# Output tiles of the first layer in steps 5 to 12, x slots in order of use, and most weight casts moved from the first layer to the conv front stage

### What is the reference?

```python
for i in range(DEPTH):                                   # DEPTH = 4
    kind, j = i % N_MIXERS, i // N_MIXERS
    h = rmsnorm(x, norm_g[i])
    if kind == 0:
        p = h @ pool_in_w[j]                             # (B,T,2E), E = 2048
        u, z = p[..., :D_INNER], p[..., D_INNER:]
        y, st = pool_mixer(u, pool_hist[j], offset, pool_w[j], pool_scale[j])   # windows 2, 4, 8, 16
        out = (y * jax.nn.silu(z)) @ pool_out_w[j]
    elif kind == 1:
        p = h @ conv_in_w[j]                             # (B,T,3E)
        a, gl, z = ...
        y, st = conv_mixer(a * jax.nn.sigmoid(gl), ...)  # depthwise width 31, LayerNorm, silu
        out = (y * jax.nn.silu(z)) @ conv_out_w[j]
    else:
        u, v, z = ...
        y, st = sgu_mixer(u, v, ...)                     # 128-position chunks, lower-triangular
        out = (y * jax.nn.silu(z)) @ sgu_out_w[j]
    x = x + out
return rmsnorm(x, final_g)
```

### What was edited?

- First layer: the output tiles stand in steps 5 to 12 instead of 5, 6, 7, 8, 10, 11, 13 and 14, and the order of the channel tiles and the norms' steps are fitted to it. In the last layer's last group they take the steps of the other groups.
- `plan_x` gives out the slots for x of the first layer in order of use instead of norm by norm.
- Casts: 6 instead of 32 in the first layer (groups 6 and 7), 4 instead of 2 in each round of the conv front (60 instead of 30); the order of `CASTS` follows.
- Conv: the first ten loads of `yd` are issued in steps 2, 3, 4 and 9 of the passage instead of one a step from 9 on; the z tiles of the last group are spread over more steps of the back; the `sv` weights are loaded one by one as their slots come free.
- The last norm sums its squares on TensorE (`DIRECT`) instead of on VectorE; a few raw weight loads at the start are issued in steps 0 to 3 instead of ahead of step 0.

```diff
-CASTS = ([("tp", i) for i in range(4)] + [("cz", i) for i in range(8)] + [("co", m) for m in range(8)]
+CASTS = ([("tp", i) for i in range(16)] + [("cz", i) for i in range(8)] + [("co", m) for m in range(8)]
          + [("sv", i) for i in range(8)] + [("suz", i) for i in range(4)]
-         + [("tp", i) for i in range(4, 16)] + [("suz", i) for i in range(4, 16)] + [("so", m) for m in range(8)]
+         + [("suz", i) for i in range(4, 16)] + [("so", m) for m in range(8)]
...
-SV_AT = [("B", 2), ("B", 3), ("B", 4), ("B", 7), ("R", 116), ("R", 48), ("A", 8), ("A", 9)]
+SV_AT = [("B", 2), ("B", 3), ("R", 116), ("B", 7), ("B", 4), ("R", 48), ("A", 8), ("A", 9)]
...
-            p = (3, 4, 5, 6, 7, 8, 9, 10) if g == MIX else (5, 6, 7, 8, 10, 11, 13, 14)
+            p = (3, 4, 5, 6, 7, 8, 9, 10) if g == MIX else (5, 6, 7, 8, 9, 10, 11, 12)
...
-SPREAD0 = (0, 4, 1, 5, 2, 8, 12, 9, 13, 6, 10, 14, 3, 11, 15, 7)
+SPREAD0 = (0, 4, 1, 5, 2, 8, 12, 9, 13, 10, 14, 11, 15, 6, 3, 7)
...
-DIRECT = (("n", 0), ("n", 1))
+DIRECT = (("n", 0), ("n", 1), ("o", 3, 8))
...
 def plan_x():
...
-    for i, nid in enumerate([("n", 0)] + NORMS):
-        for k in range(8):
+    def use_of(nid, k):
+        return -1 if nid == ("n", 0) else SQ_STEP[nid, k] - (0 if nid[0] == "n" else 1)
+    order = [(i, nid, k) for i, nid in enumerate([("n", 0)] + NORMS) for k in range(8)]
+    first = [t for t in order if t[1][0] == "n" or t[1][1] == 0]
+    order = sorted(first, key=lambda t: (use_of(t[1], t[2]), t[0], t[2])) + order[len(first):]
+    for i, nid, k in order:
+        if True:
...
-        at[n0 + (e - 20 if e < 36 else e - 8)].append((e // 16, e % 16))
+        at[n0 + (e - 20 if e < 36 else e - 8 if e < 120 else 112 + (e - 120) * 29 // 23)].append((e // 16, e % 16))
...
 def pool_weights0(self, pool, n, st):
...
-            if 3 <= g <= 6:
-                self.cast(pool)
+        if 6 <= g < MIX and ct in (0, 5, 10):
+            self.cast(pool)
...
 def pool_conv_front(self, pool, st):
...
-        if ct < 15 and i in (2, 6):
+        if ct < 15 and i in (1, 3, 5, 7):
             self.cast(pool)
...
 def pool_conv_back(self, pool, n, st):
...
-            if ct == 6:
-                pool.wait_ge(self.z_acc, 1, MIX, 15)
-                for i in range(6):
+            if ct == 5:
+                pool.wait_ge(self.z_acc, 1, MIX, 5)
+                for i in range(3):
                     self.load_cast(pool, SV_AT[i], ("sv", i))
-            if ct == 9:
+            if ct == 11:
                 pool.wait_ge(self.gate, 1, MIX, 7)
                 for i in range(6, 8):
                     self.load_cast(pool, SV_AT[i], ("sv", i))
+            for i, last in {9: ((3, 11),), 11: ((4, 13),), 13: ((5, 15),)}.get(ct, ()):
+                pool.wait_ge(self.z_acc, 1, MIX, last)
+                self.load_cast(pool, SV_AT[i], ("sv", i))
...
 def sp_conv_back(self, sp, n, st):
...
-            if 9 <= k < 19:
-                self.sp_load_y(sp, k - 9)
+            for i in {2: (0, 1, 2), 3: (3, 4), 4: (7, 8, 9), 9: (5, 6)}.get(k, ()):
+                self.sp_load_y(sp, i)
```

More of the change, by code:

```diff
@@ L208, in out_tiles @@
             return [(2, 8, ct - 1)] if 1 <= ct <= 8 else []
-        p = (4, 6, 7, 9, 10, 12, 13, 15) if g == MIX else PULLS
+        p = PULLS
         return [(3, g - 1, p.index(ct))] if ct in p else []
@@ L280 @@
 NORMS = []
-DIRECT = (("n", 0), ("n", 1))
-ONES_DIRECT = {("L0", 0, 0): (0, 1, 2), ("L0", 0, 1): (3, 4, 5), ("L0", 0, 2): (6, 7)}
+DIRECT = (("n", 0), ("n", 1), ("o", 3, 8))
+ONES_DIRECT = {("L0", 0, 0): [(("n", 1), k) for k in (0, 1, 2)], ("L0", 0, 1): [(("n", 1), k) for k in (3, 4, 5)],
+               ("L0", 0, 2): [(("n", 1), k) for k in (6, 7)]}
 SQ_FIRST = [(("n", 1), k) for k in range(3)]
@@ L295, in plan_norm @@
         SQ_AT_STEP[n].append((nid, k))
+        if nid in DIRECT and nid != ("n", 1):
+            ONES_DIRECT.setdefault(STEPS[min(n + 1, ones)], []).append((nid, k))
         if nid not in DIRECT:
@@ L317, in plan_norms @@
     todo.append((L(1, 4), ("n", 2), [L(1, 4 + k // 2) for k in range(8)], L(0, 10), [L(0, 11)] * 4 + [L(1, 8)] * 4))
-    todo.append((L(2, 4), ("n", 3), [L(2, c) for c in (4, 4, 5, 5, 6, 7, 8, 8)], L(2, 11), [L(2, 12)] * 4 + [L(2, 13)] * 4))
-    todo.append((L(3, 6), ("n", 4), [L(3, c) for c in (6, 6, 7, 7, 8, 9, 10, 10)], L(3, 12), [L(3, 13)] * 4 + [L(3, 14)] * 4))
+    todo.append((L(2, 4), ("n", 3), [L(2, c) for c in (4, 4, 5, 5, 6, 7, 8, 8)], L(2, 10), [L(2, 10)] * 4 + [L(2, 11)] * 4))
+    todo.append((L(3, 4), ("n", 4), [L(3, c) for c in (4, 4, 5, 5, 6, 7, 7, 8)], L(3, 10), [L(3, 10)] * 4 + [L(3, 11)] * 4))
     for g in range(4, MIX):
@@ L324, in plan_norms @@
             sq = [AT["EN", k + 1] for k in range(8)]
-            todo.append((sq[0], ("o", 3, 8), sq, AT["EN", 10], [AT["EN", 11]] * 8))
+            todo.append((sq[0], ("o", 3, 8), sq, AT["EN", 9], [AT["EN", 10]] * 8))
         elif (lay, g) == (0, 8):
@@ L358, in plan_x @@
                 continue
-            use = SQ_STEP[nid, k] - (0 if nid[0] == "n" else 1)
+            use = use_of(nid, k)
             assert before[nid, k] in (None, *((("n", 0), k) for k in range(8))) or n - 1 <= use, (nid, k, before[nid, k])
@@ L426, in last_in_first_layer @@
 def last_in_first_layer():
[L428 to L433, removed]
+    first = [(nid, k) for nid in NORM_BY_NO if nid[0] == "n" or nid[1] == 0 for k in range(8)]
+    followed = {X_BEFORE[t] for t in first}
+    return {X_SLOT[t]: t for t in first if t not in followed}
 X_LAST = last_in_first_layer()
@@ L458, in check_plans @@
     for i, nid in enumerate(NORM_BY_NO):
-        if i >= 3:
+        if i >= 3 and nid not in DIRECT:
             assert when[nid, 1] > NRM_STEP[NORM_BY_NO[i - 2], 7], nid
@@ L742, in tensor @@
                 self.pe_gate(pe, st)
-            for k in ONES_DIRECT.get(st, ()):
-                self.pe_ones_direct(pe, ("n", 1), k)
+            for nid, k in ONES_DIRECT.get(st, ()):
+                self.pe_ones_direct(pe, nid, k)
             for lay, g, m in OUTS[n]:
@@ L755, in pe_ones_direct @@
             self.bank["st", nid] = self.stat.take(pe, self.rs, nid)
+        T = TT[nid[-1]]
         pe.wait_ge(self.sq, nid, k)
-        pe.e.matmul(self.P(self.bank["st", nid]), lhsT=self.ones_d, rhs=self.sq_tile(nid, k, 512), start=(k == 0),
+        pe.e.matmul(self.P(self.bank["st", nid], T), lhsT=self.ones_d, rhs=self.sq_tile(nid, k, T), start=(k == 0),
                     stop=(k == 7)).then_inc(*self.ones_acc.mark(nid, k))
@@ L1782, in gpsimd @@
         self.load_raw(pool, *second[0])
[L1783 to L1789, removed]
         for n, st in enumerate(STEPS):
@@ L1885, in pool_weights0 @@
         _, g, ct = st
-        if g == 0 and ct == 0:
+        second = list(zip(FOLD0_AT[1], (("wt", 0, 2), ("wt", 0, 3), ("wg", 0, 1))))
+        if g == 0 and ct < 2:
+            pool.wait_ge(self.w_dma[WZ0_AT[ct]], "z", 0, ct)
+            self.load_raw(pool, *second[1 + ct])
+        if g == 0 and 2 <= ct < 4:
+            s, name = second[ct - 2]
+            pool.wait_ge(self.w_dma[s], *name)
+            self.load_raw(pool, WZ0_AT[ct], ("z", 0, ct))
+        if g == 0 and ct == 3:
             pool.wait_ge(self.fold_acc, 0, 0, 7)
```

### What does the profiler show before the change?

How to read it: one execution, slowest core, us unless ns; L and a number is a source line. 1 busy time by engine, 2 the same in 40 slices (tenths; PEclk the granted TensorE clock), 3 DMA queues, 4 the chain that set the end, 5 groups by cost and what they waited for, 6 DMA issues and landing times.

```text
span 3544.5 us, 60458 instructions; the slowest of 8 cores (3519.7 to 3544.5 us)
## 1 busy us (share of the span) xinstructions
PE 3399.9 (96%) x17838; PEld 1706.6 (48%) x18112; DVE 2460.8 (69%) x4064; ACT 1438.0 (41%) x2232; POOL 808.2 (23%) x1391
## 2 busy tenths in 40 slices
PE   6999998999999998899999999999999999999998
PEld 2444444555555553344554444444455544444554
DVE  3868777875787885788776545554555787777777
ACT  4434433433555555555553333333233333333332
POOL 2322332321434433000001111111111232222231
PEclk9999999999999999999999999999999999999999
DMA  8375777668767667977786767656667843333335
GB/s 174 84 191 139 174 181 185 177 205 176 150 139 135 133 129 201 268 258 213 239 257 183 186 192 204 181 182 179 199 202 217 261 155 108 114 113 105 115 130 192
DMA packets 396337, 622.66 MB, mean 176 GB/s; under 512 B 170648, under 2 KB 241816, under 8 KB 389232
## 3 DMA queue, kind: packets, MB, share of 16 engines
q0 software_dynamic: 75536, 310.38, 34.3%
q1 hardware_dynamic: 320480, 308.39, 29.5%
HBM read 556.13 MB, written 188.84 MB: 210 GB/s over the span
## 4 chain that ended last, share of the span: by engine, by line
PE 81%; DMA 7%; DVE 3%; issue 3%; POOL 2%; ACT 2%; SPq 1%; another core or an unknown queue 0%; DVEq 0%; POOLq 0%; ACTq 0%
PE ps L826 32%; PE ps L850 23%; PE ps L810 11%; PE ps L957 6%; PE ps L932 4%; DMA arena<-xin 3%; DMA arena<-wq 2%; DMA arena<-wst 2%; POOL arena L2006 2%; PE ps L884 1%; DVE arena L1352 1%; PE ps L778 1%; PE ps L975 1%; DMA wq<-arena 1%; SPq L2391 1%
## 5 line engine op out<-in xcount | busy, mean ns | idle before, releaser
L826 PE MATMUL ps<-arena 128*128 128x512 bf16 (+1 forms) x7050 | 1518.6, 363 | 36.1 <-DMA arena<-wq 7.2
L826 PEld LDWEIGHTS ps<-arena 128*128 128x128 bf16 x7168 | 691.1, 98 | 711.6 <-issue 52.2
L850 PE MATMUL ps<-arena 128*128 128x512 bf16 (+1 forms) x4541 | 954.0, 363 | 32.4 <-DVE arena L1325 12.8
L850 PEld LDWEIGHTS ps<-arena 128*128 128x128 bf16 x4608 | 451.7, 98 | 497.5 <-issue 41.7
L1432 DVE TENSOR_TENSOR arena<-arena 128x526 f32<-128x526 f32 (+9 forms) x720 | 475.9, 661 | 249.9 <-ACT arena L1081 199.5
L1054 ACT ACTIVATE arena<-ps 128x512 f32<-128x512 f32 (+1 forms) x576 | 320.1, 560 | 652.1 <-PE ps L826 578.6
L1810 POOL DMA_DIRECT2D arena<-wq x367 | 195.1, 532 | 1542.3 <-PE ps L850 629.7
L810 PE MATMUL ps<-arena 128*128 128x512 bf16 (+1 forms) x2264 | 505.2, 363 | 11.5 <-DVE arena L1352 8.6
L1081 ACT ACTIVATE arena<-ps 128x512 f32<-128x512 f32 (+1 forms) x256 | 145.3, 568 | 495.4 <-PE ps L810 477.7
L810 PEld LDWEIGHTS ps<-arena 128*128 128x128 bf16 x2304 | 225.9, 98 | 244.5 <-issue 16.4
L1325 DVE TENSOR_TENSOR arena<-ps,arena 128x512 f32<-128x512 f32 (+1 forms) x288 | 183.2, 642 | 193.3 <-PE ps L850 159.1
(11 more groups left out here) (108 smaller groups left out, 2700.6 us busy)
## 6 DMA issues: line engine op xcount, KB each, us to landing
arena<-wq POOLq DMA_DIRECT2D x439, 512.0 KB, 5.4
wq<-wst POOLq DMA_DIRECT2D x88, 512.0 KB, 9.0
xs<-arena SPq DMA_DIRECT2D x144, 256.0 KB, 6.0
arena<-xs SPq DMA_DIRECT2D x144, 256.0 KB, 7.0
arena<-wst POOLq DMA_DIRECT2D x64, 512.0 KB, 7.9
arena<-xin SPq DMA_DIRECT2D x96, 256.0 KB, 8.2
yd<-arena SPq DMA_DIRECT2D x96, 256.0 KB, 3.7
arena<-yd SPq DMA_DIRECT2D x96, 256.0 KB, 6.6
```

The costliest lines, as they stand in the source:

```text
L826: r = pe.e.matmul(self.P(b, T), lhsT=w[:, k * 256 + base:k * 256 + base + 128], rhs=self.h_view(lay, g, k, T), start=(k == 0), stop=(k == 7))
L850: r = pe.e.matmul(self.P(b, T), lhsT=w[:, c * 128:(c + 1) * 128], rhs=self.H(ym_at(lay, g, k), T), start=(k == 0), stop=(k == 15))
```

### What were the times without the change?

| what | before |
|---|---|
| median of 3 runs | 3575.25 us (3567.75 to 3582.0) |
| the profiled execution: its time, its span | 3546.24 us, 3544.5 us |
| spans of the eight cores | 3519.7 to 3544.5 us |
| PE busy, DVE busy, ACT busy, POOL busy | 3399.9, 2460.8, 1438.0, 808.2 us |
| queue of GpSimd (q0): moved, share of the 16 DMA engines' span | 310.38 MB, 34.3% |
| chain that ended last: PE, DMA, DVE | 81%, 7%, 3% |

### What happened to the run time?

New time over old: 1.0065, so slower.

| what | before | after |
|---|---|---|
| median of 14 executions | 3580.47 us | 3595.69 us |
| lowest | 3548.9 us | 3587.9 us |
| ratio to before, 95% interval | | 1.0065 (1.0042 to 1.0088) |
| the profiled execution: its time, its span | 3546.24, 3544.5 us | 3591.26, 3589.5 us |
| mean span of the eight cores in it | 3532.3 us | 3572.8 us |

The change makes the kernel slower by 0.65%, some 23 us, where 28 us less than the first median of before was forecast. (In some executions of each kernel one half of the cores ran at a lower clock; the medians hold them, the ratios and the ranges of times leave them out.) The profiled execution of before, 3546 us, is faster than every one of its executions timed here, 3549 to 3582 us, so the two traces differ by more than the two kernels do.

The account below looks back on a forecast made before the run. The prediction took TensorE, 96% busy, to bound the kernel, so only its idle time could be won. Gains of about 34 us minus 6 us for collisions left 28 us, giving 3547 us, range 3522 to 3578.

Parts of the forecast that it names:

- a share of 0.86 fits: Conv front: 30 more casts at 3 us each raise the DMA share from 0.67 to about 0.86, which should fit.
- strongest way to the slower side: Conv front: casts delay bands, projection weights and y stores some 3 us in each of 15 rounds, costing 45 us; slower 0.06.
- First layer, 23 us expected: First layer: fewer casts and x in order of use win 23 of some 30 us of stops and half-clock matmuls.
- The two stops that the prediction named: First layer: TensorE's stops of 5.57 us ahead of a norm and 12.18 us ahead of an output tile should nearly go.
- Passage, half of 8.97 us against 6 us of collisions: Earlier y loads save about half of the 8.97 us stop at 1457 us; their meeting cz weights is allowed 6 us.
- Start of the gate, 5 us expected: Spread z tiles and earlier weights win some 5 us of the 4.63 us stop at 1840 us and small waits behind it.
- The end, 1 to 2 us expected: End of the kernel: the direct sum of the last norm gives 1 to 2 us.

### Why was the prediction wrong?

**What the time went to.** Weight casts are transfers that GpSimd issues, each reading 1 MB of float32 and writing half a MB of bf16. Thirty more of them in the conv front cost some 48 us of the whole, and that is the main cause of the loss. With the casts alone put back into their old places the changed kernel takes 0.993 of the time before, with them in the front it takes 1.0065; moved alone in the old kernel they make it 1.0172. The DMA share of the front rises from 0.67 to 0.84. SyncE, which issues the stores of y and the loads of the band matrices in one order, spends 329 to 361 us of 470 on issuing where it spent 176 to 198, and a y store of 256 KB lands in 5.2 us in the median instead of 3.5, at worst in 18.0 instead of 10.1 (slowest cores). VectorE then waits 38 to 51 us a core for the five slots of y where it waited at most 2, and TensorE's band matmuls, which compute the convolution, wait for VectorE, 37.3 us instead of 1.3 on the slowest core. Thirty transfers of a sixteenth of the bytes, in the same queue and with waits of their own, cost nothing (0.9927).

**The step that failed: that a share of 0.86 fits.** The prediction put 3 us of all 16 engines on a cast and came to a share of 0.86. That was somewhat low: a cast measured at least 3.7 us, which makes an estimated 0.90 in the old length of the stage, and the 0.84 in the trace is the share of a stage that has become 56 us longer. It then argued that such a share fits, because the first layer ran at 0.84 from 500 to 585 us with TensorE busy for 84.63 of 85 us. That window ends 3.5 us ahead of the longest stop of the layer, which stood behind a load of x of 15.73 us. Twenty us more, in the same trace, read otherwise:

```profile
500.00:605.00 105.00, 92.45 (x447) 44.66 (x453) 78.20 (x133) 37.06 (x65) 30.19 (x56) 0.94 0.83 193
```

Nor does the share alone decide. With the casts put back but the slots of x given out in order of use, the same 105 us ran at 0.90 to 0.94 with TensorE busy for 100.68 to 102.95 of them, while the front at 0.84 lost a tenth of its time. A share is a mean; what counts is who waits for the transfers. In the front each slot of y comes round again after five stores, and the bands of the next round are due within it. In the longest case SyncE took 14.24 us to issue one band load, the y store behind it took 14.55 us to land, and VectorE stood for 19.76 us. The prediction had named this as its strongest way to the slower side, at 45 us and about 3590 us, and gave 0.06 to any slower outcome; the front lost 56 us by the traces.

The Trainium skill, in "DMA: Bandwidth & Descriptors", section "Issuing engines are not separate DMA queues", says that DMAs started by different engines run on the same 16 DMA engines and interleave. Casts and y stores then share these engines, and the trace agrees: with twice the casts in the front a y store took 5.2 us in the median instead of 3.5. The section also says that the sequencer's own time to start a DMA is usually small beside the transfer; here, at a DMA share of 0.93, the measurement goes the other way, with 14.24 us in SyncE for one load of 64 KB.

**First layer, 23 us expected.** About 11 us came, 12 against the kernel with the casts put back; these are means of eight cores that lie up to 41 us apart, so they are rough. The two stops that the prediction named went away, as did the slow loads of x (14.0 to 6.1 us in the median). The term was too large because it was read from one core: from 200 to 780 us TensorE was idle for 33 us on the slowest core, but for 21 us in the mean of the eight, and that mean fell to 10. Each stop had its own part of the change. With the casts moved alone the waits ahead of norms fell to at most 1.3 us a core, but a wait behind VectorE's add of x of up to 8.0 us was left; with the slots reordered and the casts in place one of 14.1 us was left on the slowest core. A new stop of 13.2 us on the slowest core, for a load of h at the start of the front, and one of 6.3 us for a raw weight took some of it back; neither was followed up.

**Passage, half of 8.97 us against 6 us of collisions.** The passage takes 51.5 us instead of 58.5, and 51.7 to 52.4 in the other kernels that have its new order of y loads; with the casts moved alone it stays at 58.5. But the 7 us did not come where they were forecast, so here the size was luck. The stop at the start of the conv back was 3.3 to 9.0 us on the eight cores before and is 5.4 to 10.3 after; that it fell from 8.97 to 6.78 holds for the slowest cores only. What went is an earlier stop, of 3.4 to 8.1 us on each core, in which TensorE waited for ScalarE's copies of folded weights. On the slowest core of before, the stores that those copies wait for stood in SyncE's order behind a y load that took 12.60 us to issue; in the changed kernel, which issues these loads earlier, the passage holds no stop of that kind. The 6 us allowed for y loads that meet the weights were too much: the waits for weights in the passage are 0.9 to 4.1 us a core, beside up to 4.3 before.

**Start of the gate, 5 us expected.** Nothing came. The conv back took 401.7 us before and 401.8 to 402.7 us in all other kernels. The stop ahead of the gate is 4.01 us after 4.63 on the slowest cores; on all eight cores of after it is 3.5 to 5.8 us, behind a load of weights.

**The end, 1 to 2 us expected.** The last layer and the end take 730.0 us in each of the four kernels that have this part of the change, and 728.2 in each of the two that have not. Which of the direct sum and the moved output tiles of the last group costs the 1.8 us was not tried.

**What stays open.** The changed kernel without its casts is 0.7% faster than the kernel before when they are timed together, yet its profiled execution has the same mean span (3533.4 and 3532.3 us). The profiled execution of before was a fast one of that kernel, 3546 us against 3575 in the median, so one trace cannot show where those 25 us lie, beyond the 6 us of the passage. How much of a y store's delay is SyncE's issuing and how much its landing was not parted by a run, and neither was the time of the DMA engines from that of the memory; more slots for y, or band loads issued from another engine, would have asked the first.

### What carries over to other kernels?

Before transfers that nobody waits for are moved into a stage, look for the transfer there with the fewest buffers behind it, here y stores with five slots, and ask how much later it may be issued and may land; the mean DMA share does not say it. A window that is to show that a load fits must hold the stops too. With two casts in each round of some 35 us the front took 528 us; a third one in each round cost 14 us of the stage, a fourth another 38.5. A change of many parts wants each part timed alone: here a gain of 0.7% and a loss of 1.4% came together as a loss of 0.65%.

### What did the runs show of the hardware that was not expected?

The time that SyncE takes to issue a transfer grew with the traffic of another queue. In the changed kernel one band load of 64 KB took 14.24 us to issue at 913 us, at a DMA share of 0.93, and the three ahead of it 0.55, 2.46 and 0.75 us. From 900 to 1370 us all of SyncE's issues took 176 to 198 us before, 225 to 278 with three casts a round and 329 to 361 with four. The small strided transfers suffered most: `o_conv` stores of 75 KB landed in 9.1 to 17.4 us in the median on the eight cores instead of 2.5 to 3.6, y stores of 256 KB in 4.7 to 6.7 us instead of 3.1 to 4.9. And a cast's own time to landing grew with the number of casts, from 7.3 to 8.1 us with two a round to 8.7 to 11.4 with three and 11.4 to 12.7 with four.
